# Last norm of a two-block transformer: high-weight products by token tile, low ones after; two value copies ahead of weight splits

### Which function is being tuned?

```python
x = x + (merged @ w_out[l].astype(jnp.float32)).astype(x.dtype)
h2 = _rmsnorm(x, norm_ffn_g[l])
x = x + _conv_glu_ffn(h2, ffn_w_up[l], ffn_conv_w[l], ffn_conv_b[l], ffn_w_down[l]).astype(x.dtype)
...
def _conv_glu_ffn(h, w_up, conv_w, conv_b, w_down):
    T = h.shape[1]
    a, v = jnp.split(h @ w_up.astype(jnp.float32), 2, axis=-1)
    ap = jnp.pad(a, ((0, 0), (CONV_W - 1, 0), (0, 0)))
    a = sum(ap[:, j:j + T] * conv_w[j].astype(jnp.float32) for j in range(CONV_W)) + conv_b.astype(jnp.float32)
    return (jax.nn.gelu(a, approximate=False) * v) @ w_down.astype(jnp.float32)
```

### What was edited?

In the tail of the last norm `wide_tile` goes. `first_hi` multiplies the high weights of one token tile (by high and low rows in one product of 256 columns), for the two gate pieces and then for the two up pieces as well; `first_lo` multiplies the low weights of one piece by the high rows of both tiles, when all high products are done, and only then gives its slot free. The second tile's transposes stand behind the gate's high products of the first tile. The up chunk uses banks 2 and 3 in place of 6 and 7. On VectorE the low halves of the first gate chunk come later (one ahead of the second tile's rows, one behind), on ScalarE two of the first tile's eight high rows move behind the last squares. In two other places a copy of a value tile moves ahead of the splits.

```diff
--- before.py
+++ after.py
@@ -365,7 +365,7 @@
 
         def up_banks(f, j):
 
-            return (0 if f == 2 and j == 0 else 4), 6
+            return (0, 2) if f == 2 and j == 0 else (4, 6)
 
 
         def tensor_program(pe):
@@ -405,21 +405,24 @@
                             pe.matmul(ps[:, bank, 0:256], p.lo[:, k, :], X.h[:, k, :], start=False, stop=False)
                 m.then_inc(S["w_used"], 1)
 
-            def wide_tile(p, bank, t):
-
-                if not t:
-                    pe.wait_ge(S["w_lo"], p.n + 1)
+            def first_hi(n, t, after):
+
                 r = slice(128 * t, 128 * t + 128)
                 for k in range(8):
-                    if p is C["g2_0"].pieces[0]:
+                    if after:
                         pe.wait_ge(S["n_lo"], 56 + 8 * t + k + 1)
-                    for part in ("hi", "lo") if k == 0 else ("lo", "hi"):
-                        if part == "hi":
-                            m = pe.matmul(two(ps[:, bank, :])[:, :, r], p.hi[:, k, :], XT2[:, k, :, r], start=k == 0, stop=k == 7)
-                        else:
-                            pe.matmul(ps[:, bank, r], p.lo[:, k, :], XTh[:, k, r], start=False, stop=False)
-                if t:
-                    m.then_inc(S["w_used"], 1)
+                    for i in n:
+                        p = first[i]
+                        if not t and k == 0:
+                            pe.wait_ge(S["w_hi"], p.n + 1)
+                        pe.matmul(two(ps[:, i, :])[:, :, r], p.hi[:, k, :], XT2[:, k, :, r], start=not t and k == 0, stop=False)
+
+            def first_lo(i):
+                p = first[i]
+                pe.wait_ge(S["w_lo"], p.n + 1)
+                for k in range(8):
+                    m = pe.matmul(ps[:, i, 0:256], p.lo[:, k, :], XTh[:, k, :], start=False, stop=k == 7)
+                m.then_inc(S["w_used"], 1)
 
             def tm(name, X, k0, K, banks, second=None):
 
@@ -591,11 +594,12 @@
                             m.then_inc(S["f_first"], 1)
 
                 for j in range(NJ):
+                    if f == 2 and j == 0:
+                        continue
                     if j >= 1:
                         pe.wait_ge(S["f_gate"], NJ * f + j)
-                    if f < 2 or j:
-                        for i, p in enumerate(C[f"g{f}_{j}"].pieces):
-                            wide(p, X, 4 + i)
+                    for i, p in enumerate(C[f"g{f}_{j}"].pieces):
+                        wide(p, X, 4 + i)
                     if j >= 1:
                         pe.wait_ge(S["f_up"], NJ * f + j)
                     elif f == 0:
@@ -1097,12 +1101,15 @@
             tile_rows(0)
             tm_piece("mo3", Xm, 4, 8, 3, 1, 1).then_inc(S["w_used"], 1)
             pe.wait_ge(S["mo_add"], 2)
-            for i, p in enumerate(C["g2_0"].pieces):
-                wide_tile(p, i, 0)
-            pe.wait_ge(S["n_lo"], 64)
+            first = C["g2_0"].pieces + C["u2_0"].pieces
+            first_hi((0, 1), 0, True)
             tile_rows(1)
-            for i, p in enumerate(C["g2_0"].pieces):
-                wide_tile(p, i, 1)
+            pe.wait_ge(S["mo_add"], 4)
+            first_hi((2,), 0, False)
+            first_hi((3,), 0, False)
+            first_hi((0, 1, 2, 3), 1, True)
+            for i in range(4):
+                first_lo(i)
             X = Rows(XTh, XTl, S["n_lo"], [56 + 8 + k + 1 for k in range(8)])
             feed_forward(2, X)
 
@@ -1624,8 +1631,8 @@
                 act.activation(xn[:, t, c], xr[:, t, c], ACT.Square, scale=D ** -0.5,
                                accum_out=half_sq[t][half]).then_inc(S["half_sq"], 1)
 
-            def tile_hi(t, g):
-                for k in range(8):
+            def tile_hi(t, g, tiles=range(8)):
+                for k in tiles:
                     b, half = half_bank(k, (4, 5, 6, 7))
                     n, o = 56 + 8 * t + k, 256 * half + 128 * t
                     act.wait_ge(S["n_T"], n + (1 if half else 3))
@@ -1638,8 +1645,9 @@
             half_square(0, 1)
             past("mo2")
             half_square(1, 0)
-            tile_hi(0, gain2(32))
+            tile_hi(0, gain2(32), range(6))
             half_square(1, 1)
+            tile_hi(0, gain2(32), range(6, 8))
             past("mo3")
             tile_hi(1, gain2(32))
             act.wait_ge(S["gains"], 3)
@@ -1760,6 +1768,8 @@
                 for j in range(NJ):
                     e = NJ * f + j + 1
                     bg, bu = up_banks(f, j)
+                    if f == 2 and j == 0:
+                        lo_to(end(f"g{f}_{j}") - 1 + NSP)
                     dve.wait_ge(S["w_used"], end(f"g{f}_{j}"))
                     dve.tensor_reduce(two(f_sum[j % 2]), ps[:, bg:bg + 2, :].rearrange("p b (a t) -> p b t a", a=2), AX.X, ALU.add).then_inc(S["f_gate"], 1)
                     past(f"g{f}_{j}")
@@ -1960,8 +1970,8 @@
             sb_rest(1)
             sb_turned(4)
             sb_sums(5)
+            first_tile(Vs[:, 0, 512:1024], "sbv1b", 1, "sbv_dve")
             past("sbv1a")
-            first_tile(Vs[:, 0, 512:1024], "sbv1b", 1, "sbv_dve")
             past("sbv1b")
             sb_turned(5)
             sb_sums(6)
@@ -2127,10 +2137,10 @@
                 dve.wait_ge(S["h_n"], t + 1)
                 dve.wait_ge(S["hg_act"], t + 1)
                 dve.tensor_tensor(hg[:, t, :], hg[:, t, :], o, ALU.mult).then_inc(S["h_z"], 1)
+            first_tile(fv[:, 0, :], "fvb", 1, "fv_dve")
             past("fva")
             head_sums(1)
             past("fvb")
-            first_tile(fv[:, 0, :], "fvb", 1, "fv_dve")
             for k in range(4):
                 b, half = half_bank(k, (4, 5))
                 rest(yah[:, k, :], yal[:, k, :], b, half, gain2(48, 1), "ya_hi", k + 1, "ya_lo")
@@ -2261,11 +2271,11 @@
             half_add(0, 1)
             normed(7, (0,))
             half_add(1, 0)
-            past("mo2")
             tile_lo(0, gain2(32), range(4))
             half_add(1, 1)
             tile_lo(0, gain2(32), range(4, 8))
             normed(7, (1,))
+            lo_to(end("mo2") - 1 + NSP)
             tile_lo(1, gain2(32), range(8))
             past("mo3")
             feed_forward(2)
```

### Where does the old version spend its time?

How to read it: one execution, slowest core, us unless ns; L and a number is a source line. 1 busy time by engine, 2 the same in 40 slices (tenths; PEclk the granted TensorE clock), 3 DMA queues, 4 the chain that set the end, 5 groups by cost and what they waited for, 6 DMA issues and landing times.

```text
span 1308.9 us, 17685 instructions
## 1 busy us (share of the span) xinstructions
PE 1289.3 (99%) x7313; PEld 1109.8 (85%) x7313; DVE 882.5 (67%) x1035; ACT 688.8 (53%) x960; POOL 111.0 (8%) x176
## 2 busy tenths in 40 slices
PE   7999999999999999999999999999999999999999
PEld 6889897988888888788888888898877888888887
DVE  4566664776666676876576666767885566887775
ACT  4655554644444656564554444565555654654553
POOL 7200100100000100030100000101330003000000
PEclk9999999999999999999999999999999999999999
DMA  8753653555555543354356555563544435455552
GB/s 260 246 169 134 198 172 104 196 193 187 187 188 188 189 161 124 135 178 144 129 192 194 190 188 184 178 194 98 161 149 143 159 131 191 135 188 192 193 194 97
DMA packets 156113, 223.64 MB, mean 171 GB/s; under 512 B 6103, under 2 KB 107635, under 8 KB 156032
## 3 DMA queue, kind: packets, MB, share of 16 engines
q1 hardware_dynamic: 154240, 218.18, 50.7%
q0 software_dynamic: 1664, 4.27, 1.1%
q10 hardware_dynamic: 128, 0.05, 0.0%
HBM read 221.44 MB, written 1.05 MB: 170 GB/s over the span
## 4 chain that ended last, share of the span: by engine, by line
PE 90%; DVE 5%; ACT 3%; POOL 1%; issue 1%; DMA 1%; SPq 0%; ACTq 0%
PE ps L403 18%; PE ps L405 9%; PE ps L450 9%; PE ps L451 9%; PE ps L452 9%; PE ps L388 5%; PE ps L390 5%; PE ps L389 5%; PE ps L585 4%; PE ps L587 4%; PE ps L586 4%; DVE wlo L1663 2%; PE ps L897 1%; PE ps L472 1%; ACT whi L1124 1%; PE ps L520 1%
## 5 line engine op out<-in xcount | busy, mean ns | idle before, releaser
L1124 ACT ACTIVATE whi<-raw 128x1024 fp32r<-128x1024 f32 x412 | 425.9, 1052 | 347.1 <-PE ps L403 163.7
L1663 DVE TENSOR_TENSOR wlo<-raw,whi 128x1024 fp32r<-128x1024 f32 x411 | 492.9, 1229 | 169.8 <-ACT whi L1124 166.9
L403 PE MATMUL ps<-RR,whi 128*128 128x512 f32 x1040 | 359.1, 396 | 0.0
L405 PE MATMUL ps<-RR,wlo 128*128 128x256 f32 x1040 | 268.9, 279 | 0.1
L450 PE MATMUL ps<-whi,RR 128*128 128x512 f32 x592 | 238.3, 402 | 3.1 <-DVE ar L1726 1.6
L452 PE MATMUL ps<-whi,RR 128*128 128x512 f32 x592 | 231.0, 390 | 0.0
L451 PE MATMUL ps<-wlo,RR 128*128 128x512 f32 x592 | 231.0, 390 | 0.0
L403 PEld LDWEIGHTS ps<-RR,whi 128*128 128x128 f32 x1040 | 187.6, 188 | 35.9
L405 PEld LDWEIGHTS ps<-RR,wlo 128*128 128x128 f32 x1040 | 196.0, 188 | 12.1 <-DVE RR L1693 0.4
L388 PE MATMUL ps<-RR,whi 128*128 128x256 f32 x512 | 147.3, 288 | 2.9 <-DVE RR L1693 1.4
L390 PE MATMUL ps<-RR,wlo 128*128 128x256 f32 x512 | 144.8, 283 | 0.0
(11 more groups left out here) (337 smaller groups left out, 1279.2 us busy)
## 6 DMA issues: line engine op xcount, KB each, us to landing
raw<-in_ffn_w_gate_up SPq DMA_DIRECT2D x44, 1024.0 KB, 5.1
raw<-in_ffn_w_down SPq DMA_DIRECT2D x33, 1024.0 KB, 5.0
raw<-in_w_in SPq DMA_DIRECT2D x28, 1024.0 KB, 5.1
raw<-in_ffn_w_up SPq DMA_DIRECT2D x22, 1024.0 KB, 5.1
raw<-in_xa_w_kv SPq DMA_DIRECT2D x16, 1024.0 KB, 5.2
raw<-in_sb_w_qkv SPq DMA_DIRECT2D x12, 1024.0 KB, 5.1
raw<-in_ml_w_in SPq DMA_DIRECT2D x11, 1024.0 KB, 7.8
raw<-in_xa_w_q SPq DMA_DIRECT2D x8, 1024.0 KB, 5.3
```

What stands on the lines that cost most here:

```text
L403: m = pe.matmul(two(ps[:, bank, :]), p.hi[:, k, :], XT2[:, k, :, :], start=k == 0, stop=k == 7)
L405: pe.matmul(ps[:, bank, 0:256], p.lo[:, k, :], X.h[:, k, :], start=False, stop=False)
L1124: act.activation(p.hi, p.raw, ACT.Copy).then_inc(S["w_hi"], 1)
L1663: dve.tensor_tensor(p.lo, p.raw, p.hi.bitcast(F32), ALU.subtract).then_inc(S["w_lo"], 2 if p.n == 2 else 1)
```

### What were the times without the change?

| | before |
|---|---|
| median of 3 runs | 1312.08 us (1310.54 to 1313.65) |
| profiled execution, its own time | 1310.67 us |
| its span | 1308.9 us |
| TensorE matmul busy | 1289.3 us (99%) |
| VectorE busy | 882.5 us (67%) |
| ScalarE busy | 688.8 us (53%) |
| chain that ended last | PE 90%, DVE 5%, ACT 3% |
| granted TensorE clock | 1.0 |

### What did the forecast say?

The prediction took TensorE to bound the kernel. Net 1.8 us from the norm plus 1.0 and 0.4 from the two value copies gave 3.2 us off 1312.1: 1308.9 us, range 1306.9 to 1311.4.

### Faster or slower?

The edit hardly moved the run time (-0.34%).

The changed kernel took 1306.84 us (1306.54 to 1307.02, six runs) where the kernel before, in the same comparison, took 1310.73 us (1310.34 to 1313.65): a ratio of 0.9966, 95% interval 0.9956 to 0.9975, so 3.9 us less by the medians. The spans of the two profiles are 1304.8 and 1308.9 us, 4.1 us apart.

What follows compares the result with a forecast made beforehand.

Steps and rivals of the forecast that it cites:

- the norm's term: Last norm: reordered and fewer TensorE products gain 2.1 us, VectorE may take back 0.3, net 1.8 us.
- the second norm's advance: Last norm: VectorE's two splits of 2.35 us leave the first tile's front, so the second norm comes some 1.6 us earlier.
- 16 products fewer: Last norm on TensorE: 96 products cost about 11.0 us at 0.10 to 0.115 us each, transposes 0.9; 1.8 us less.
- The wait for the gate's reduction: Behind the up chunk: the next gate product waits for a split and the 1.23 us reduction, from 1130.8 to 1131.6.
- What VectorE was to take back: Chunks after the last norm: VectorE, almost full, may take back 0.3 us of the 2.1 us gained.
- The strongest way to the other side: Chunks after the norm: late splits and low products starve them, costing 2 us more than gained; 1313.5 us; slower 0.08.
- The two copies: Value copies: the first wait of 1.07 us gives 1.0; the second, 1.62 us, only 0.4, as transposes need VectorE's scaling.

### Why was the prediction wrong?

The forecast took 3.2 us off a base of 1312.1 us, so 1308.9 us with a range from 1306.9 to 1311.4. The measured time is 1306.84 us: the direction was right, and the time lies just under the range. Two errors add up to the 2.06 us between forecast and measurement. The larger one is the base: 1312.1 us was the median of three executions, this kernel's executions fall near 1310.5 or near 1312.2 us, and over six of them its median was 1310.73 us, 1.35 less. The other is the gain, 3.9 us instead of 3.2. Either of them alone would have left the time inside the range.

**The main cause of the measured gain.** At the last norm, which treats two tiles of 128 tokens one after the other, the second tile's norm and transposes come earlier. The stretch from the first tile's transposes to the second's fell from 8.12 to 5.80 us, and everything behind it kept its length (183.10 and 183.04 us). It took both sides. In the kernel before, VectorE ended the second tile's scaling at 1122.10 us and TensorE, which had issued products without a pause since 1120.53, reached the transposes at 1122.27. The change leaves 16 products ahead of these transposes instead of 32. With this order and count on TensorE but VectorE's and ScalarE's order of before, the stretch took 8.01 us, as TensorE just waited 1.57 us for the norm; with only ScalarE's order of before it took 6.92 us. So with TensorE's new order in place, 2.2 of the 2.3 us hang on two moves off TensorE: VectorE's two splits (2.35 us) out of the way of the first tile's rows, worth 1.09 us, and the last squares two high rows earlier on ScalarE, worth 1.12 us. TensorE's new order is what makes this possible, as its first products no longer need the low halves. No run has the new orders on the other engines with TensorE's old one: by the program that would come to a stop, as TensorE would want a low half ahead of the second transposes that VectorE makes only behind the rows from them.

**The step that failed: the size of the norm's term.** The prediction took net 1.8 us from the norm: 2.1 us gained, less 0.3 that VectorE would take back. The stage gave 2.38 us, so about 0.3 us were missing in the gain, and the 0.3 us of loss did not come. It was not the products that were cheaper: behind the second transposes they started every 0.118 us (10.30 us for 87), where 0.10 to 0.115 was forecast. It was the second norm's advance, put at 1.6 us, which is 2.2 to 2.3: VectorE's scaling of the second tile began 7.20 us after the first transposes before and 4.98 after, and the transposes came 2.32 us earlier. The last squares on ScalarE, from which that norm follows, start as soon as the last sum is there, 3.17 us after the first transposes (1115.62 less 1112.45), where before it was 5.40 (1119.55 less 1114.15). How the 1.6 us came about the prediction does not say.

**Fewer products and an earlier norm do not simply add.** The prediction argued its term first from 16 products fewer at 0.115 us, 1.8 us, and then from the earlier norm. With TensorE's whole new order and the other engines' old one, 191.05 us passed from the first transposes to the last product, and 191.21 us with the copies alone, both at the full clock: 0.16 us for TensorE's side by itself. With the gate's low products merged and put last, but the up chunk and the other engines' order as before, the lowest run was that of the copies alone (1309.22 and 1309.28 us), though at a mean clock of 0.999. With the early norm, splitting the merged products in two again, in their place behind the second transposes, cost 0.75 us in the profile and 0.9 by the medians (1307.77 us), because they filled a wait of 0.75 us that stood there. These halves cost nearly as much as whole ones: 32 products of 128 columns took 3.52 us, 0.11 us each, and 48 of 256 columns 5.82 us, 0.12 us each, every one with its own weight load of 0.19 us. The page "TensorE: Matmul & The Clock Gate" of the Trainium skill says, in its section "Back-to-back issue gap", that in a stream of weight loads and matmuls both set the spacing. The trace agrees, as half the columns hardly change it.

**The wait for the gate's reduction was right.** The prediction had the next gate product wait 0.8 us for a split and the reduction; the trace has 0.75 us.

**What VectorE was to take back did not come.** The prediction set 0.3 us for starved chunks behind the norm. Behind the wait for the reduction, at 1129.67 us, the profile shows no further wait of TensorE, and the stretch from the second transposes to the end is 183.04 us in three kernels: the changed one, the one with both engines' order as before, and the one with ScalarE's alone. The strongest way to the other side, starvation worth more than the gain, did not happen either; a late slot delays one split, and its cost is within those 0.75 us.

**The two copies were right.** The first was forecast at 1.0 us and gave 1.03: from a mark before it to the product behind it 26.66 us pass in the changed kernel and 27.69 in the one before. The second was forecast at 0.4 and gave 0.22 with the copies alone and 0.37 in the changed kernel's profile: from that product to the norm 583.60 us pass before, 583.38 with the copies alone, 583.23 after. A wait of 1.62 us was replaced by one of 1.28 us, as the transposes behind it need VectorE's scaling, and this began only 0.16 us nearer (960.87 less 530.55 before, 959.38 less 529.22 after). With the copies alone the norm began 1.28 us earlier. The changed kernel's profile shows 1.70 us; 0.30 of them are there ahead of both copies, and the start of an execution scatters by that much: the mark before the first copy lies between 502.56 and 503.27 us in the eleven profiles.

### What carries over to other kernels?

Where a bounding engine stands in a loop with others (products, sums, norm, transposes), count what ends its next wait before you count its instructions, and look whether a second path is ready at the same moment. Here products and norm met within 0.2 us, and TensorE's side alone was worth 0.16 us, both together 2.4. Deferring the part that needs the late operand is worth it for what it frees on the other engines' queues, here 2.35 us of splits ahead of a chain of small steps. A wait behind which another operand is due on the same queue moves rather than goes: 1.62 us became 1.28. And a base of three executions, where executions scatter by 1.7 us, can be off by a good part of the gain: here by 1.35 us, for a gain of 3.9.

### What did the runs show of the hardware?

With ScalarE's order at the norm as before, TensorE stands in a single wait of 1.57 us ahead of the second transposes. In one execution the granted clock fell within it, when TensorE had been idle for 1.3 us (1118.51 to 1119.80), to 0.50 (1.2 of 2.4 GHz) for 3.3 us; in another execution of the same kernel, with the same wait, it stayed at 1.0. The part from the norm to the end took 1.4 us longer in the first (191.36 and 189.96 us; 1309.80 and 1308.11 us in all). The kernel with merged low products alone showed a fall of about the same length, from 1122.1 to 1125.5 us, beginning 1.4 us behind the end of such a wait. The page "TensorE: Matmul & The Clock Gate" of the Trainium skill says, in its section "What's actually happening", that the same kernel can meet the gate at different points from run to run; this pair of executions agrees.

Whether this explains the scatter of the times is open. For the kernel with ScalarE's order as before it fits: its two short executions (1308.08 and 1308.11 us) show a mean clock of 1.0, and eight of the nine longer ones 0.998 or 0.999. The kernel before scatters as much (1310.17 to 1313.42 us in 28 executions), though its longest wait between the two sets of transposes is 0.36 us, and six of its 13 long executions show a mean clock of 1.0; half the clock for 3.3 of 1309 us would show as 0.999. So something else lengthens at least these six, and no run shows what. The changed kernel stayed within 0.5 us in six runs, but the one with the up chunk multiplied at once, whose norm comes as early, took 1309.18 us in one of six where the others took 1307.05 to 1307.67. That the change takes the long executions away is therefore not shown.
